# Attention items of 256 queries and two key tiles, two values accumulators in turn, and items that run on from one attention to the next

## The chip, the cores and the metric

The kernel runs on 8 cores of one Trainium2 chip, each with its own engines: TensorE (PE, matmuls; PEld is its weight load), VectorE (DVE), ScalarE (ACT), GpSimd (POOL) and SyncE (SP, which here only issues DMAs). The cores exchange nothing; each does its share of the rows. The metric is the device time of the slowest core in microseconds.

## The reference

Two layers (DEPTH 2) run over prompt tokens (16 sequences of 256) and over latent tokens (4 sequences of 2048, with 256 cached context keys each). The model width is 1024. Cut to what matters:

```python
def _attend(q, k, v):                      # 8 heads of 64, 2 key/value heads
        s = jnp.einsum('bqkgd,btkd->bkgqt', qblk, k).astype(jnp.float32) * scale
        p = jax.nn.softmax(s, axis=-1)
        return jnp.einsum('bkgqt,btkd->bqkgd', p.astype(v.dtype), v)
...
    xn = _rmsnorm(x, norm_g) * (1 + scl) + shift
    proj = xn @ w_in
    q, k, v, z_a, h_c, b_c, c_c, z_c, u_p, z_p = jnp.split(proj, SPLIT_IDX, axis=-1)
...
    attn = _attend(q, k_all, v_all) * jax.nn.silu(z_a)
    conv = b_c * _short_conv(c_c * h_c, conv_w, conv_b) * jax.nn.silu(z_c)
    pool = _pool_mix(u_p, pool_w, pool_scale) * jax.nn.silu(z_p)
    out = jnp.concatenate([attn, conv, pool], axis=-1) @ w_out
    return x + gate * out, k, v
```

Latent queries see 2048 + 256 keys (18 tiles of 128), prompt queries the 256 of their own sequence (2 tiles).

## The kernel before, in words

Each core has 512 prompt rows (two sequences) and one latent sequence half: it computes keys and values of all 2048 latent rows of its sequence in both layers, the queries of all four groups of 512 rows in layer 0 and of two groups in layer 1. That makes six latent attentions, in this order: S0[0], S0[1], S0[2], S0[3] (layer 0), S1[0], S1[1] (layer 1), called here the first to the sixth. The prompt attentions P0 and P1 run inside the second and the sixth.

An attention is a row of items. An item is one key tile of 128 keys against 512 queries of one head pair j (0 to 3; two heads, one per key/value head, sit in the lower and the upper 64 partitions). `scores` makes two matmuls of 512 columns with a contraction of 64, which fill PSUM banks 0 and 1 (line 947; line 955 for prompts, four matmuls of 256 columns); ScalarE takes the exponential of all 1024 columns into `pt`, a ring of three (line 1174); `values` makes eight matmuls with `pt` as weights and 65 columns of values (the 65th sums the probabilities, line 983) into banks 4 and 5. A latent head pair has 18 items, a prompt one 2. There are 72 items in an attention, 80 in the second and the sixth, 448 in all. TensorE's order within item n is: scores n, values n-1, then filler. The scores of item n wait for the exponential of item n-1, as there is one set of score banks. Only in the fifth attention (`PAIRED`) is there a second set, banks 2 and 3: there scores, values and filler go two items at a time.

Filler is all other work of the kernel: norms (N), key and value projections (KV, KT), queries (Q, QC, QT), gates (Z), convolution and pooling features (f, H, PO), output units (O, one row tile of 128 by 512 columns; OA is such a unit begun without the last head), modulation (MA, MT), final norms (F). The table `PROGRAM` lists it by attention in order; `spread` cuts the units into chunks (`CHUNKS`) and deals them out by their cost (`COST`) over the items from `LEAD` to the last minus `TAIL`, or up to an item named by ("by", n). All engines walk the same table, each doing its part of a unit. Filler matmuls take their PSUM banks from a ring: 6, 7, 2, 3, in the fifth attention 6 and 7 alone.

When a head pair ends, VectorE (`gated`, lines 1516 to 1538) takes reciprocals of the sums, multiplies (1530), multiplies by the gates (1538) into `att`; TensorE transposes that (`attended`, line 819) and VectorE copies it into `mix` (1435). The accumulator (banks 4 and 5) is free for the next head pair once line 1530 (for a part of a head, lines 1517 or 1524) has read it. The first and the fifth attention start before all keys are there: some heads run in two parts (`FIRST_KEYS`, `LAST_KEYS`). At the end of an attention `values` of the last item is issued before the next attention's first scores.

Output units: eight matmuls (861), a product with the gate (VectorE, 1444) and an addition to the residual rows (GpSimd 1708, in the sixth attention's right half VectorE 1448). Then for the last layer a square on ScalarE (1136), the root on GpSimd (1613, 1614), a product on VectorE (1454) and the store.

## Time and profile before

| | us |
|---|---|
| times of the two runs | 1071.22 and 1167.64, median 1119.43 |
| the profiled execution: own time | 1071.49 |
| the profiled execution: span of its slowest core (core 3) | 1069.9 |
| spans of the eight cores | 1060.1 to 1069.9 |
| mean granted TensorE clock of core 3 | 0.920 |

The profile is that of core 3. Its page gives busy times, the span in 40 slices, the chain of work that ended last and the costliest groups of instructions; the trace behind it answers by stretch, by line and in order of time. In the page's chain TensorE has 56% of the span, VectorE 13%, ScalarE 11%. The exponentials of the six attentions start at 126.3, 277.3, 464.9, 606.7, 757.6 and 884.1 us; the last one ends at 1044.6.

### The profile page before, as it was taken

The numbers are of one execution on the slowest core, as the hardware profiler recorded it, in microseconds if no ns is written. First come the engines' busy times: TensorE is split into PE (matmuls) and PEld (weight loads), VectorE is DVE, ScalarE is ACT, GpSimd is POOL, SyncE is SP. The second block draws the span as 40 slices with busy tenths as digits, with TensorE's granted clock in tenths as the row PEclk, the third lists the DMA queues.
The fourth block names the chain that finished last, engine by engine and source line by source line (L and its number), as shares of the span: only waits on it lengthen the run. The fifth ranks groups of instructions, "written<-read, shape, count | busy, mean of one in ns | idle before, by whom it ended". The sixth has DMA issues, their size and how long they took to land.

```text
span 1069.9 us, 20858 instructions; the slowest of 8 cores (1060.1 to 1069.9 us)
## 1 busy us (share of the span) xinstructions
PE 874.2 (82%) x7932; PEld 425.9 (40%) x7932; DVE 545.3 (51%) x964; ACT 630.9 (59%) x792; POOL 350.3 (33%) x407
## 2 busy tenths in 40 slices
PE   2447479899699989989988778678879889999994
PEld 0233244444354444434333344433445345444441
DVE  0136545566545767544635144453337375575546
ACT  0132676667465555657665756766577876666662
POOL 0216524034024235413420144242154232532414
PEclk9967799999899989999999589898899988999998
DMA  9797810305500000330233169304013001110102
GB/s 219 222 247 153 197 46 2 79 2 52 49 21 1 21 11 21 119 80 11 70 86 98 41 110 193 68 2 129 1 42 69 1 2 41 41 60 2 51 29 99
DMA packets 41299, 74.54 MB, mean 70 GB/s; under 512 B 8880, under 2 KB 17328, under 8 KB 41200
## 3 DMA queue, kind: packets, MB, share of 16 engines
q1 hardware_dynamic: 27600, 53.12, 16.6%
q0 software_dynamic: 13600, 20.09, 12.8%
q8 instruction: 64, 1.05, 0.4%
q14 instruction: 35, 0.29, 0.1%
HBM read 79.90 MB, written 9.45 MB: 84 GB/s over the span
## 4 chain that ended last, share of the span: by engine, by line
PE 56%; DVE 13%; ACT 11%; issue 7%; DMA 6%; POOL 4%; SPq 1%; DVEq 0%; ACTq 0%; POOLq 0%
PE pp L795 11%; PE pp L947 10%; PE pp L983 9%; PE pp L861 8%; ACT pt L1174 6%; PE pp L766 4%; PE pp L745 4%; DMA xb<-xs 3%; PE pp L704 3%; PE pp L661 2%; PE pp L681 2%; DVE R L1230 1%; DVE R L1325 1%; DVE R L1299 1%; DMA qg<-w_ada 1%
## 5 line engine op out<-in xcount | busy, mean ns | idle before, releaser
L1174 ACT ACTIVATE pt<-pp 128x1024 bf16<-128x1024 f32 x448 | 454.5, 1023 | 256.8 <-PE pp L947 240.5
L795 PE MATMUL pp<-xn,wi 128*128 128x512 bf16 x672 | 170.1, 387 | 1.6 <-DVE R L1407 0.6
L947 PE MATMUL pp<-qg,kv 64*128 64x512 bf16 x576 | 118.0, 406 | 42.6 <-ACT pt L1174 40.0
L983 PE MATMUL pp<-kv,pt 128*128 128x65 bf16 x2304 | 125.3, 199 | 7.7 <-DVE R L1530 4.1
L983 PEld LDWEIGHTS pp<-kv,pt 128*128 128x128 bf16 x2304 | 90.0, 100 | 77.8 <-issue 74.2
L1708 POOL TENSOR_TENSOR xb<-R,xb 128x512 f32<-128x512 f32 x60 | 76.1, 1275 | 89.0 <-DVE R L1444 87.4
L947 PEld LDWEIGHTS pp<-qg,kv 64*128 64x128 bf16 x576 | 27.9, 93 | 148.9 <-ACT pt L1174 88.2
L1628 POOL TENSOR_SCALAR ss<-ss 128x8 f32<-128x8 f32 x42 | 10.6, 252 | 219.3 <-DVE ss L1270 219.1
L795 PEld LDWEIGHTS pp<-xn,wi 128*128 128x128 bf16 x672 | 59.4, 99 | 57.1 <-issue 4.3
L1635 POOL TENSOR_TENSOR rs<-ss,half 128x8 f32<-128x8 f32 x42 | 70.8, 1687 | 9.0 <-POOL ss L1628 8.7
L1444 DVE TENSOR_TENSOR R<-pp,gbc 128x512 f32<-128x512 f32 x64 | 43.3, 687 | 53.4 <-PE pp L861 47.7
L1701 POOL TENSOR_TENSOR mixf<-R 128x512 bf16<-128x512 f32 (+1 forms) x16 | 18.4, 1152 | 153.7 <-DVE R L1407 153.7
L861 PE MATMUL pp<-wo,qg 128*128 128x512 bf16 x228 | 63.7, 391 | 5.6 <-DVE R L1444 4.5
L1230 DVE TENSOR_SCALAR R<-xb,rstd 128x1024 bf16<-128x1024 f32 x52 | 38.5, 799 | 50.2 <-POOL rstd L1614 43.9
L861 PE MATMUL pp<-wo,mixf 128*128 128x512 bf16 x228 | 62.9, 389 | 0.0
L745 PE MATMUL pp<-wi,xn 128*128 128x512 bf16 x224 | 59.4, 392 | 3.3 <-DVE xn L1245 1.7
L766 PE MATMUL pp<-wi,xn 128*128 128x512 bf16 x224 | 59.4, 395 | 0.0
L947 PE MATMUL pp<-qg,xb 64*128 64x512 bf16 x288 | 53.0, 402 | 6.4 <-ACT pt L1174 6.2
L681 PE MATMUL pp<-identb,R 128*128 128x128 bf16 x416 | 38.6, 258 | 23.7 <-DVE R L1230 23.7
L983 PE MATMUL pp<-xb,pt 128*128 128x65 bf16 x1152 | 55.2, 196 | 2.5 <-DVE xb L1524 1.4
L983 PEld LDWEIGHTS pp<-xb,pt 128*128 128x128 bf16 x1152 | 42.3, 99 | 34.3 <-issue 33.4
L1307 DVE CAST R<-pp 128x512 bf16<-128x512 f32 x32 | 22.0, 688 | 52.8 <-ACT R L1084 52.8
(193 smaller groups left out, 1291.7 us busy)
## 6 DMA issues: line engine op xcount, KB each, us to landing
wo<-w_ada SPq DMA_DIRECT2D x48, 256.0 KB, 5.5
qg<-w_ada SPq DMA_DIRECT2D x48, 256.0 KB, 4.3
xb<-xs SPq DMA_DIRECT2D x5, 2048.0 KB, 14.7
wi<-w_in POOLq DMA_DIRECT2D x2, 3072.0 KB, 33.3
wi<-w_in POOLq DMA_DIRECT2D x4, 1024.0 KB, 27.0
ys<-xb SPq DMA_DIRECT2D x8, 512.0 KB, 2.7
mixf<-rows POOLq DMA_DIRECT2D x14, 256.0 KB, 8.0
gbc<-gsc SPq DMA_DIRECT2D x6, 512.0 KB, 4.5
```

The costliest lines, as they stand in the source:

```text
L681: tr = first(e.transpose(bankb[b][:, kk * 512 + i * 128:kk * 512 + (i + 1) * 128], ybf[:, i, (2 * kp + kk) * 128:(2 * kp + kk + 1) * 128], ...
L745: mm = first(e.matmul(banks[b], lhsT=xn_of(t)[:, k, i * 128:(i + 1) * 128], rhs=wi[:, k, QO:QO + 512], start=(k == 0), stop=(k == 7)))
L766: mm = first(e.matmul(banks[b], lhsT=xn_of(t)[:, k, i * 128:(i + 1) * 128], rhs=wi[:, k, ZAO:ZAO + 512], start=(k == 0), stop=(k == 7)))
L795: mm = first(e.matmul(banks[b], lhsT=wi[:, k, FEATS[name]:FEATS[name] + 128], rhs=xn_of(t)[:, k, :], start=(k == 0), stop=(k == 7)))
L861: mm = first(e.matmul(banks[b], lhsT=(mix(t)[:, k, :] if k < 4 else feats(t, k - 4))[:, i * 128:(i + 1) * 128], rhs=wo[:, k, nn * 512:(nn ...
L947: mm = e.matmul(banks[st + ab], lhsT=KT[64 * ab:64 * ab + 64, kt * 128:(kt + 1) * 128], rhs=q[64 * ab:64 * ab + 64, j, :], start=True, sto ...
L983: mm = e.matmul(banks[4 + ab][:, 66 * i:66 * i + 65], lhsT=pt[:, idx % NPT, ab * 512 + i * 128:ab * 512 + (i + 1) * 128], rhs=V[:, vt, ab, ...
L1174: e.activation(out=pt[:, idx % NPT, :], in_=pp[:, st * 512:(st + 2) * 512], func=AF.Exp, scale=0.125)._wait_ge(*at("st", a, idx)).then_inc ...
L1230: e.tensor_scalar(out=ybf[:, i, :], in0=rows_of(t, i), scalar1=r[:, i:i + 1], scalar2=None, op0=ALU.mult).then_inc(*up("dve_yb", t, i))
L1444: e.tensor_tensor(out=R3[:, m % 2, :], in0=bank(t, "o", i, nn), in1=gbc[:, nn * 512:(nn + 1) * 512], op=ALU.mult).then_inc(*up("dve_om", t ...
L1635: e.tensor_tensor(out=rs[:, s, :], in0=ss[:, s, :], in1=half[:], op=ALU.pow).then_inc(*up("pool_rs", *key))
L1708: e.tensor_tensor(out=x, in0=R3[:, m % 2, :], in1=x, op=ALU.add)._wait_ge(*at("dve_om", t, i, nn)).then_inc(*up("pool_acc", t, i, nn))
```

## The change

An item is now two key tiles against 256 queries of a head pair (half h, row tiles 2h and 2h + 1): four score matmuls of 256 columns, one exponential of 1024 columns, eight values matmuls, all into one bank. `VALUE_BANKS` 4 and 5 take turns by segment. A latent head half has nine items, a prompt one has one; there are 448 items as before, and 64 head halves to gate instead of 32 heads, through two halves of `att`, `rcp` and R4 in turn. In an attention all four heads of half 0 come first, then those of half 1, so an attention can begin when the first two query tiles are there, and output units of row tiles 0 and 1 need half 0 only. There is one set of score banks everywhere (`AHEAD` 1) and four filler banks everywhere. Items are numbered through (`ITEMS`, `BASE`): the first scores of an attention precede the last values of the one before, and `LEAD` and `TAIL` are 0, so every item takes filler. The gated values of a head half are transposed two items after its end (`TURNED_AT`; one for prompts) instead of three. In the fifth and first attention the order of the head parts changes; in the first, item 24 is the first that needs all keys (item 32 before). The modulation matmuls inside the attentions go to two banks, and VectorE copies the first and adds the second. The last output units are dealt out anew.

```diff
+LEAD, TAIL = 0, 0
...
+AHEAD = 1
+SCORE_BANKS = ((0, 1), (2, 3))[0:AHEAD]
+VALUE_BANKS = (4, 5)
+FILLER_BANKS = (6, 7, 2, 3)
...
+    S0[1]: segments_of(S0[1], 0) + segments_of(P0, 0) + segments_of(P0, 1) + segments_of(S0[1], 1),
+    S0[2]: segments_of(S0[2], 0) + segments_of(S0[2], 1),
...
+    return [(s, t, j, h, kts[n:n + 2], n == 0, n + 2 == len(kts)) for s, (t, j, h, kts) in enumerate(SEGMENTS[a]) for n in range(0, len(kts), 2)]
...
+ITEMS = [(a,) + item for a in LATENT for item in attention_items(a)]
+BASE = {a: [x[0] for x in ITEMS].index(a) for a in LATENT}
...
+CLOSED = {g + AHEAD: (a, s) for g, (a, s, t, j, h, kts, first, last) in enumerate(ITEMS) if last}
+TURNED_AT = {}
+for _g, (_a, _s) in CLOSED.items():
+    if ends_head(_a, _s):
+        TURNED_AT.setdefault(_g + (1 if SEGMENTS[_a][_s][0][0] == "P" else 2), []).append(SEGMENTS[_a][_s][0:3])
...
-        ("f", S0[0], "zp0"), ("f", S0[0], "u1"), ("KT", K0[3]), ("by", 26), ("f", S0[0], "u0"), ("f", S0[0], "h0"), ("f", S0[0], "c0"),
+        ("f", S0[0], "zp0"), ("f", S0[0], "u1"), ("KT", K0[3]), ("by", 23), ("f", S0[0], "u0"), ("f", S0[0], "h0"), ("f", S0[0], "c0"),
...
-        ("f", S1[1], "zc1"), ("f", S1[1], "b1"), ("idle", 6), ("OA", S1[1], 0, 0), ("OA", S1[1], 0, 1), ("OA", S1[1], 1, 0), ("OA", S1[1], 1, 1)]),
-    (None, [("OA", S1[1], 2, 0), ("AT", S1[1], 3), ("F", P1, 3), ("O", S1[1], 0, 0), ("O", S1[1], 0, 1), ("O", S1[1], 1, 0), ("O", S1[1], 1, 1),
-        ("O", S1[1], 2, 0), ("OA", S1[1], 2, 1), ("O", S1[1], 2, 1), ("OA", S1[1], 3, 0), ("O", S1[1], 3, 0), ("F", S1[1], 0), ("O", S1[1], 3, 1),
-        ("F", S1[1], 1), ("F", S1[1], 2), ("F", S1[1], 3)]),
+        ("f", S1[1], "zc1"), ("f", S1[1], "b1"), ("O", S1[1], 0, 0), ("O", S1[1], 0, 1), ("O", S1[1], 1, 0), ("O", S1[1], 1, 1),
+        ("F", P1, 3), ("F", S1[1], 0), ("OA", S1[1], 2, 0), ("OA", S1[1], 2, 1), ("OA", S1[1], 3, 0)]),
+    (None, [("OA", S1[1], 3, 1), ("AT", S1[1], 3, 1), ("F", S1[1], 1), ("O", S1[1], 2, 0), ("O", S1[1], 2, 1), ("O", S1[1], 3, 0), ("O", S1[1], 3, 1),
+        ("F", S1[1], 2), ("F", S1[1], 3)]),
 ]
...
+            def scores(g):
+                a, s, t, j, h, kts, start, stop = ITEMS[g]
...
+                st = SCORE_BANKS[g % AHEAD][0]
+                wait_once(("dve_qt", t, 2 * h + 1))
...
+                for kk, kt in enumerate(kts):
+                    for ab in range(2):
+                        k0 = (2 * h + kt) * 128 if t[0] == "P" else kt * 128
+                        mm = e.matmul(banks[st + ab][:, kk * 256:(kk + 1) * 256], lhsT=KT[64 * ab:64 * ab + 64, k0:k0 + 128],
+                                      rhs=q[64 * ab:64 * ab + 64, j, h * 256:(h + 1) * 256], start=True, stop=True)
+                        if (kk, ab) == (0, 0) and before:
+                            mm._wait_ge(*at(*before[-1]))
+                mm.then_inc(*up("st", g))
+                freed[st] = freed[st + 1] = [("act_exp", g)]
...
+            def values(g):
+                a, s, t, j, h, kts, start, stop = ITEMS[g]
+                KT, V = kv_of(t)
+                b = VALUE_BANKS[SEGMENT_LIST.index((a, s)) % len(VALUE_BANKS)]
+                if start:
+                    wait(*freed[b])
...
+                for kk, kt in enumerate(kts):
+                    vt = 2 * h + kt if t[0] == "P" else kt
+                    for ab in range(2):
+                        for i in range(2):
+                            c = 66 * (2 * ab + i)
+                            x = ab * 512 + kk * 256 + i * 128
+                            mm = e.matmul(banks[b][:, c:c + 65], lhsT=pt[:, g % NPT, x:x + 128], rhs=V[:, vt, ab, 0:65],
+                                          start=(start and (kk, ab, i) == (0, 0, 0)), stop=(stop and (kk, ab, i) == (1, 1, 1)), skip_group_check=True)
+                mm.then_inc(*up("pv", g))
+                if stop:
+                    freed[b] = [("dve_o", a, s)]
+
...
-                for p in range(0, n, ahead):
-                    for idx in range(p, p + ahead):
-                        scores(idx)
-                    if p:
-                        for idx in range(p - ahead, p):
-                            values(idx)
-                    for idx in range(p, p + ahead):
-                        for _ in range(counts[idx]):
+                for p in range(0, n, AHEAD):
+                    g0 = BASE[a] + p
+                    for g in range(g0, g0 + AHEAD):
+                        scores(g)
+                    for g in range(g0, g0 + AHEAD):
+                        if g >= AHEAD:
+                            values(g - AHEAD)
+                        for _ in range(counts[g - BASE[a]]):
                             next(feed)
-                        if idx in turned:
...
+                        for x in TURNED_AT.get(g, ()):
+                            for _ in attended(*x):
...
-                for idx in range(n - ahead, n):
-                    values(idx)
...
-                for idx in range(n):
-                    if idx < NPT and items_before(a):
-                        wait(("pv",) + items_before(a))
...
-                    if a in PAIRED and idx % 2 and idx > 1:
-                        wait(("pv", a, idx - 3))
-                    st = 2 * (idx % 2) if a in PAIRED else 0
...
+                        st = SCORE_BANKS[g % AHEAD][0]
+                        e.activation(out=pt[:, g % NPT, :], in_=pp[:, st * 512:(st + 2) * 512], func=AF.Exp,
+                                     scale=0.125)._wait_ge(*at("st", g)).then_inc(*up("act_exp", g))
...
+                if kk == 0 or (l, n) in MODS_WHOLE:
+                    if m >= 0:
+                        wait(("acc", "mt") + MOD_ORDER[m])
+                    e.tensor_copy(out=strip(l, n), in_=bank("ma", l, n, 0))._wait_ge(*at("pe_ma", l, n, kk)).then_inc(*up("dve_mv", l, n, kk))
+                else:
+                    wait(("dve_mv", l, n, 0))
+                    e.tensor_tensor(out=strip(l, n), in0=bank("ma", l, n, 1), in1=strip(l, n),
+                                    op=ALU.add)._wait_ge(*at("pe_ma", l, n, 1)).then_inc(*up("dve_mv", l, n, 1))
...
+            def gated(a, s):
...
+                b = VALUE_BANKS[n % len(VALUE_BANKS)]
+                o = banks[b][:, 0:264].rearrange("p (v i d) -> p v i d", v=2, i=2)
+                last = [g for g, x in enumerate(ITEMS) if x[0:2] == (a, s)][-1]
+                e.wait_ge(*at("pv", last))
...
+                p = HEADS.index((t, j, h)) % 2
+                for x in heads_before((t, j, h)):
+                    wait(("dve_at",) + x, ("acc", x[0], "at") + x[1:])
...
+                e.wait_ge(*at("dve_rc", t, j, h))
+                t1 = R4[:, 256 * p:256 * (p + 1)].rearrange("p (v i d) -> p v i d", v=2, i=2)
+                m = e.tensor_tensor(out=t1, in0=src, in1=rcp[:, p].unsqueeze(3).to_broadcast([128, 2, 2, 64]), op=ALU.mult)
+                if whole_segment(t, kts):
+                    m.then_inc(*up("dve_o", a, s))
...
```

The order of instructions, as the built programs have it, at three places. On TensorE, at the handover from the second to the third attention (L947 or L950 scores, L983 or L980 values, L795 or L805 filler matmuls of the convolution features, L805 before or L815 now a pooling matmul). Before:

```order
549 L947 MATMUL pp<-qg,kv 128x512 x2
550 L983 MATMUL pp<-kv,pt 128x65 x8
551 L795 MATMUL pp<-xn,wi 128x512 x6
552 L947 MATMUL pp<-qg,kv 128x512 x2
553 L983 MATMUL pp<-kv,pt 128x65 x16
554 L947 MATMUL pp<-qg,kv 128x512 x4
555 L983 MATMUL pp<-kv,pt 128x65 x8
556 L795 MATMUL pp<-xn,wi 128x512 x6
557 L947 MATMUL pp<-qg,kv 128x512 x2
```

and now:

```order
560 L950 MATMUL pp<-qg,kv 128x256 x4
561 L980 MATMUL pp<-kv,pt 128x65 x8
562 L805 MATMUL pp<-xn,wi 128x512 x2
563 L815 MATMUL pp<-R,pwb 128x512
564 L805 MATMUL pp<-xn,wi 128x512 x2
565 L950 MATMUL pp<-qg,kv 128x256 x4
566 L980 MATMUL pp<-kv,pt 128x65 x8
567 L805 MATMUL pp<-xn,wi 128x512 x6
568 L950 MATMUL pp<-qg,kv 128x256 x4
569 L980 MATMUL pp<-kv,pt 128x65 x8
570 L805 MATMUL pp<-xn,wi 128x512 x6
571 L950 MATMUL pp<-qg,kv 128x256 x4
```

Before, the last two values groups stand together, scores of two items follow each other and three items in a row have no filler between them; now each item has scores, values and filler.

On TensorE, in the fifth attention, where queries and gates of the next group are projected (L745 and L766 before, L755 and L776 now). Before:

```order
1101 L947 MATMUL pp<-qg,xb 128x512 x4
1102 L983 MATMUL pp<-xb,pt 128x65 x16
1103 L766 MATMUL pp<-wi,kv 128x512 x6
1104 L819 MATMUL pp<-identb,att 128x128 x4
1105 L947 MATMUL pp<-qg,xb 128x512 x4
1106 L983 MATMUL pp<-xb,pt 128x65 x16
1107 L745 MATMUL pp<-wi,kv 128x512 x4
1108 L947 MATMUL pp<-qg,xb 128x512 x4
```

and now:

```order
1196 L950 MATMUL pp<-qg,xb 128x256 x4
1197 L980 MATMUL pp<-xb,pt 128x65 x8
1198 L755 MATMUL pp<-wi,kv 128x512 x2
1199 L776 MATMUL pp<-wi,kv 128x512 x2
1200 L950 MATMUL pp<-qg,xb 128x256 x4
1201 L980 MATMUL pp<-xb,pt 128x65 x8
1202 L776 MATMUL pp<-wi,kv 128x512 x2
1203 L950 MATMUL pp<-qg,xb 128x256 x4
1204 L980 MATMUL pp<-xb,pt 128x65 x8
1205 L776 MATMUL pp<-wi,kv 128x512 x2
1206 L950 MATMUL pp<-qg,xb 128x256 x4
1207 L980 MATMUL pp<-xb,pt 128x65 x8
```

Before, two items' scores (x4) and values (x16) stand together, with the filler of both behind them; now every item stands alone, with two to four filler matmuls.

On TensorE, behind the last scores (L830 transposes the last head half, L835/L845 or L854/L864 are begun and ended output units, L861 whole ones). Before:

```order
1432 L947 MATMUL pp<-qg,xb 128x512 x2
1433 L983 MATMUL pp<-xb,pt 128x65 x16
1434 L835 MATMUL pp<-wo,qg 128x512 x3
1435 L835 MATMUL pp<-wo,mixf 128x512 x4
1436 L819 MATMUL pp<-identb,att 128x128 x4
1437 L845 MATMUL pp<-wo,qg 128x512 x5
1438 L835 MATMUL pp<-wo,qg 128x512 x3
1439 L835 MATMUL pp<-wo,mixf 128x512 x4
1440 L845 MATMUL pp<-wo,qg 128x512
1443 L845 MATMUL pp<-wo,qg 128x512
1444 L861 MATMUL pp<-wo,qg 128x512 x4
1445 L861 MATMUL pp<-wo,mixf 128x512 x4
```

and now:

```order
1588 L950 MATMUL pp<-qg,xb 128x256 x4
1589 L980 MATMUL pp<-xb,pt 128x65 x8
1590 L854 MATMUL pp<-wo,qg 128x512
1591 L854 MATMUL pp<-wo,mixf 128x512 x4
1592 L854 MATMUL pp<-wo,qg 128x512 x3
1593 L854 MATMUL pp<-wo,mixf 128x512 x4
1594 L980 MATMUL pp<-xb,pt 128x65 x8
1595 L830 MATMUL pp<-identb,att 128x128 x2
1596 L864 MATMUL pp<-wo,qg 128x512 x4
```

On VectorE at the same place (L1527/L1532 reciprocal, L1444/L1450 gate product, L1448/L1454 addition, L1454/L1460 final product). Before:

```order
743 L1454 SCALAR_TENSOR_TENSOR xb<-xb,rstd 128x1024
744 L1444 TENSOR_TENSOR R<-pp,gbc 128x512 x2
745 L1448 TENSOR_TENSOR xb<-R,xb 128x512
746 L1444 TENSOR_TENSOR R<-pp,gbc 128x512 x2
747 L1448 TENSOR_TENSOR xb<-R,xb 128x512
748 L1444 TENSOR_TENSOR R<-pp,gbc 128x512 x2
749 L1448 TENSOR_TENSOR xb<-R,xb 128x512
750 L1444 TENSOR_TENSOR R<-pp,gbc 128x512
751 L1454 SCALAR_TENSOR_TENSOR xb<-xb,rstd 128x1024
752 L1444 TENSOR_TENSOR R<-pp,gbc 128x512
753 L1448 TENSOR_TENSOR xb<-R,xb 128x512
754 L1454 SCALAR_TENSOR_TENSOR xb<-xb,rstd 128x1024 x3
```

and now:

```order
906 L1532 RECIPROCAL rcp<-pp 128x4
907 L1535 TENSOR_TENSOR R<-pp,rcp 128x256
908 L1543 TENSOR_TENSOR att<-R,qg 128x2x2x64
909 L1441 COPY qg<-pp 128x256
910 L1460 SCALAR_TENSOR_TENSOR xb<-xb,rstd 128x1024
911 L1450 TENSOR_TENSOR R<-pp,gbc 128x512 x2
912 L1454 TENSOR_TENSOR xb<-R,xb 128x512
913 L1450 TENSOR_TENSOR R<-pp,gbc 128x512 x2
914 L1454 TENSOR_TENSOR xb<-R,xb 128x512
915 L1460 SCALAR_TENSOR_TENSOR xb<-xb,rstd 128x1024 x2
```

Behind the last head, eight output units remained for VectorE before and four remain now; on TensorE the last whole unit behind a bank wait is gone.

## Rows read from the trace of the kernel before

**Rows 1.** The page: busy us (share of the span) and number of instructions

```profile
PE 874.2 (82%) x7932; PEld 425.9 (40%) x7932; DVE 545.3 (51%) x964; ACT 630.9 (59%) x792; POOL 350.3 (33%) x407
```

**Rows 2.** By stretches: busy us by engine, granted clock, DMA share, GB/s

```profile
606.00:757.00 151.00, 115.34 (x1131) 59.27 (x1130) 65.46 (x111) 98.45 (x123) 50.53 (x54) 0.86 0.45 89
757.00:883.00 126.00, 109.28 (x1145) 54.77 (x1145) 65.37 (x117) 91.53 (x116) 47.31 (x57) 0.93 0.13 24
883.00:1045.00 162.00, 155.45 (x1359) 72.02 (x1357) 93.67 (x162) 105.53 (x128) 53.82 (x64) 0.98 0.11 37
```

**Rows 3.** Timeline (start, us, engine, line), second attention, a full item

```profile
450.02 0.39 PE L947 MATMUL pp<-qg,kv 64*128 64x512 bf16 x2
...
450.34 0.42 PE L983 MATMUL pp<-kv,pt 128*128 128x65 bf16 x8
...
450.60 1.46 PE L795 MATMUL pp<-xn,wi 128*128 128x512 bf16 x6
...
451.99 0.39 PE L947 MATMUL pp<-qg,kv 64*128 64x512 bf16 x2
```

**Rows 4.** Timeline, handover into the third attention

```profile
464.85 1.02 ACT L1174 ACTIVATE pt<-pp 128x1024 bf16<-128x1024 f32 x1 [0.93 <-PE pp L947]
...
465.93 0.39 PE L947 MATMUL pp<-qg,kv 64*128 64x512 bf16 x2 [1.12 <-ACT pt L1174]
...
466.36 1.02 ACT L1174 ACTIVATE pt<-pp 128x1024 bf16<-128x1024 f32 x1 [0.49 <-PE pp L947]
```

**Rows 5.** Timeline, fifth attention: score matmuls of two pairs of items

```profile
866.40 0.61 PE L947 MATMUL pp<-qg,xb 64*128 64x512 bf16 x4
...
868.83 0.61 PE L947 MATMUL pp<-qg,xb 64*128 64x512 bf16 x4
```

**Rows 6.** Groups by line: values matmuls; busy, mean ns, idle before and releasers

```profile
L983 PE MATMUL pp<-kv,pt 128*128 128x65 bf16 x2304 | 125.3, 199 | 7.7 <-DVE R L1530 4.1 <-ACT pt L1174 3.1 <-DVE mixf L1517 0.4
...
L983 PE MATMUL pp<-xb,pt 128*128 128x65 bf16 x1152 | 55.2, 196 | 2.5 <-DVE xb L1524 1.4 <-ACT pt L1174 0.8 <-DVE R L1530 0.2
...
L983 PE MATMUL pp<-kvp,pt 128*128 128x65 bf16 x128 | 7.0, 200 | 2.6 <-DVE R L1530 2.4 <-issue 0.2
```

**Rows 7.** Timeline, ScalarE at the handover into the sixth attention

```profile
884.10 1.02 ACT L1174 ACTIVATE pt<-pp 128x1024 bf16<-128x1024 f32 x1 [2.76 <-PE pp L947]
```

**Rows 8.** By stretches, seven microseconds around that handover

```profile
880.00:887.00 7.00, 4.72 (x54) 3.38 (x53) 6.51 (x14) 3.07 (x3) 0.00 (x0) 0.50 0.00 1
```

**Rows 9.** Timeline, second attention, items of prompt P0

```profile
363.12 0.39 PE L955 MATMUL pp<-qg,kvp 64*128 64x256 bf16 x4
...
363.45 0.42 PE L983 MATMUL pp<-kv,pt 128*128 128x65 bf16 x8
...
368.52 1.89 PE L795 MATMUL pp<-xn,wi 128*128 128x512 bf16 x8
```

**Rows 10.** Timeline, from the last exponential on

```profile
1043.55 1.02 ACT L1174 ACTIVATE pt<-pp 128x1024 bf16<-128x1024 f32 x1 [0.73 <-PE pp L947]
...
1049.26 1.28 DVE L1444 TENSOR_TENSOR R<-pp,gbc 128x512 f32<-128x512 f32 x2
...
1051.76 1.28 DVE L1444 TENSOR_TENSOR R<-pp,gbc 128x512 f32<-128x512 f32 x2
...
1057.48 1.89 PE L861 MATMUL pp<-wo,qg 128*128 128x512 bf16 x4 [4.49 <-DVE R L1444]
...
1061.75 0.69 DVE L1448 TENSOR_TENSOR xb<-R,xb 128x512 f32<-128x512 f32 x1
```

**Rows 11.** Groups by line: score weight loads, and transposes of gated values

```profile
L947 PEld LDWEIGHTS pp<-qg,kv 64*128 64x128 bf16 x576 | 27.9, 93 | 148.9 <-ACT pt L1174 88.2 <-issue 58.2
...
L819 PE MATMUL pp<-identb,att 128*128 128x128 bf16 x128 | 13.5, 233 | 2.4 <-DVE att L1538 1.9 <-DVE qg L1335 0.5
```

**Rows 12.** Groups by line: VectorE casts from PSUM of 512 and 256 columns

```profile
L1307 DVE CAST R<-pp 128x512 bf16<-128x512 f32 x32 | 22.0, 688 | 52.8 <-ACT R L1084 52.8
...
L1261 DVE CAST R<-pp 128x256 bf16<-128x256 f32 x16 | 6.7, 422 | 43.5 <-ACT xb L1073 30.7 <-ACT kv L1073 12.7
```

419 lines of the change are left out of this document (181 added, 238 removed).

## The prediction

> **What bounds the kernel now.** I read the page's busy times first. TensorE is busy 82% of the 1069.9 us span, ScalarE 59%, VectorE 51% [rows 1]: TensorE leads, but it is not always full. The view by stretches puts this in place: in the fifth attention TensorE works 109.28 of 126 us, in the sixth 155.45 of 162 [rows 2]. So the kernel must be read item by item, from the timeline.
>
> A full item (two score matmuls, eight values matmuls, six filler matmuls) starts at 450.02 and the next at 451.99: 1.97 us, with 0.32 us from scores to values, 0.26 us of values and the rest filler [rows 3]. Nothing waits there: TensorE is the bound. An item with no filler is bound by the loop through the single set of score banks instead: exponentials start at 464.85 and 466.36, 1.51 us apart, while TensorE is idle 1.12 us for ScalarE's exponential [rows 4]. So an item costs the larger of 1.51 us and 0.67 us plus its filler, where 0.67 is 1.97 minus six matmuls of 0.216 (a group of eight takes 1.89 us, one of six 1.46 [rows 3, 9]: 0.215 apiece). Up to about 0.86 us of filler, four matmuls, is free. The fifth attention alone has two sets of score banks; there two items with six filler matmuls take 2.43 us (866.40 to 868.83 [rows 5]), where two separate items with four and two would take 3.02.
>
> What TensorE waits for beside the exponential: to begin values while VectorE still reads the accumulator, 4.1 + 0.4 + 1.4 + 0.2 + 2.4 = 8.5 us in all [rows 6]; and the ends of each attention, below.
>
> **The change, part by part.** The sum is made against the profiled execution, 1071.5 us by its own time and 1069.9 by its span. The median of the two times shown, 1119.4, lies halfway between two far apart, 1071.2 and 1167.6; my forecast belongs to the lower.
>
> 1. Handovers, filler. Before, the first and last item of each attention have no filler and the accumulator is drained between them; now all items take filler and the next attention's first scores precede the last values. Twelve items were empty, each with room for 0.86 us that costs nothing. Where the other items are TensorE-bound this is time won: eight items (first to third and sixth attention), 8 x 0.86 = 6.9. The fourth and fifth have many light items already and win little. I take -6 (bounds 0 and -10).
>
> 2. Handovers, drain. At the handover into the third attention ScalarE idles 0.93 us ahead of the exponential at 464.85, with its own 1.02 that is 1.95 instead of 1.51, so 0.44 lost; into the sixth it idles 2.76 us ahead of 884.10, which makes 3.78, 2.27 lost [rows 4, 7]. The five handovers, these two the smallest and the largest, come to 4.7. They go: -4.7.
>
> 3. Handovers, clock. In the seven microseconds around the handover into the sixth attention, where TensorE stood idle in turns, the granted clock is 0.50, the lower of the two levels (1.2 GHz), throughout [rows 8]. TensorE works 4.72 us of it, and at 2.4 GHz that would be half, 2.4 us less. If all five handovers were like it and all idle went, that is 11 at most, and 0 at least. Other stalls cause such drops too, so I take -5.
>
> 4. Two accumulators in turn. The 8.5 us of accumulator waits go if VectorE has one more segment of time to read. With four-item-or-longer segments that is sure; in the prompt heads a segment is now one item. I take -7 (0 to -8.5).
>
> 5. The tail. Before, after the last exponential (start 1043.55, 1.02 us long) VectorE drains eight output units; it starts them at 1049.26, needs 2.50 us per row tile (two products and an addition: 1049.26 to 1051.76), but the last addition begins at 1061.75 and ends at 1062.44, since TensorE waits 4.49 us for a bank and only then, at 1057.48, runs the last unit's matmuls [rows 10]. Now four units run inside the attention and four remain, all begun ahead: two row tiles, 1049.26 + 5.0 = 1054.3, less about 0.6 for smaller gating operations. 1062.4 - 53.7 gives -8.7. What follows (square, rstd, final product, store) is as before. For this, 25 more matmuls stand ahead of the last exponential (32 + 21 against 28), each 0.216: +5.4.
>
> 6. Fifth attention with one set of score banks. In its last 30 items 29 have no more than four filler matmuls. As pairs they took 2.43 each, now 2 x 1.51 = 3.02: 15 x 0.59 = +8.9; eleven light items earlier add at most 2. The filler gets four banks instead of two, which takes some bank waits away. I take +7 (bounds +3 and +25; the upper one is the length of the fourth attention, 151 us for as many items with one set of banks, less the fifth's 126 [rows 2]).
>
> 7. Score matmuls in halves. The count of columns stays; weight loads double from two to four per item. The prompt items already have this form: 363.12 to 363.45, 0.33 us to the first values against 0.32 [rows 9, 3]. 432 items by 3 to 10 ns: +1.5. Weight loads of the 64-row form take 93 ns each on their own row [rows 11]; if one more pair per item lay open, it would be 432 x 0.093 = +40, a rival below. The Trainium skill (TensorE: Matmul & The Clock Gate, LDWEIGHTS) puts a load at columns over 1.2, about 107 ns for 128 columns however few rows it has, and lets it overlap running matmuls only where row groups differ; as the second pair reuses the row groups of the first, that reading gives an estimate of 432 x 0.107 = +46. This case's prompt rows disagree with it.
>
> 8. VectorE. 64 head halves instead of 32 heads. A 256-column cast from PSUM takes 0.42 us against 0.69 for 512 [rows 12]: half the columns cost 0.61 of the price. A head's two gating products and its copy are priced as three such casts (2.07 us, and 2.5 in halves), with a short reciprocal more it is 0.6 us a head, so 32 x 0.6 = 19 us more on an engine that idles half the time. It is hidden behind TensorE in most items; if the cover were gone it costs 19. The transposes of a head are also asked for two items after its end instead of three, and eight prompt segments follow each other item by item. I take +4 (0 to +19). The modulation's second copy (an addition, eight more) hides likewise.
>
> 9. Keys of the last group are needed at item 24 of the first attention instead of 32, and their work is pressed into 23 items from 26: +1 (0 to +4).
>
> Sum: -6 -4.7 -5 -7 -8.7 +5.4 +7 +1.5 +4 +1 = -12.5. From 1071.5 that is 1059.
>
> **The rivals.**
> (a) The handovers' clock and the accumulators bring their full worth (-11, -8.5), the fillers' four banks cancel half of part 6 (+3), VectorE hides all: -6 -4.7 -11 -8.5 -8.7 +5.4 +3 +1.5 = -29, so 1042. For it: waits and clock drops cluster at these places. Against: the fourth attention's granted clock averages 0.86 over 151 us [rows 2], so most of its lower stretches are far from a handover.
> (b) The fifth attention falls to its upper bound: -12.5 + 18 = +5.5, so 1077, no change. For it: two sets of banks also hide ScalarE's other work. Against: TensorE has only 109 us of work there.
> (c) Slower: TensorE meets VectorE at every head half. Place: the transposes of the gated values, now 64 groups; price: the waits of a late gate, 1.9 us in all now [rows 11], but 0.6 us and more apiece if VectorE lags by one operation. 64 x 0.6 = +38 gives 1097. It decides from 0.53 us apiece, (21 + 12.5)/64. Against it: the order leaves two whole items, 3 us or more, for 1.3 us of gating. For it: VectorE is busy 545.3 us, 51% of the span [rows 1], and that in bursts.
> (d) Open weight loads, part 7: -12.5 + 40 - 1.5 = 1097 as well. The prompt rows speak against it.
> (e) The gains don't arrive: idle merely moves from handovers into other waits. That is -0 to -4: 1069.
>
> **How the numbers follow.** My forecast (1052 to 1066) 0.40; (a) 0.27; (e) 0.12; (b) 0.10; (c) 0.09; (d) 0.02. Of the forecast's own spread a tenth lies under 1050. Two per cent, about what a measurement of this kernel can tell from no change, is 1050 and 1093. Faster: (a) and a little of the forecast, 0.32. Slower: (c) and (d), 0.11. Same: 0.57. The range, 1037 to 1080, takes in (a) with some excess, (b), (e), and leaves out (c), (d) and the far end of (a).
>
> **What would show it.** Handovers: exponentials no more than 2.0 us apart across them and granted clock at full there. Accumulators: TensorE's waits for VectorE ahead of values under 1.5 us in all. Tail: about 17 us from the end of the last exponential to the end of the span instead of 25.3. Fifth attention: 130 to 136 us instead of 126 and exponentials 1.51 us apart in its last thirty items. Scores: 0.33 us to the first values. VectorE: about 565 us busy, and the transposes' waits for the gated values under 4 us. I am wrong if the sum of TensorE's waits for VectorE grows, or if the granted clock in the fifth attention falls under 0.9 because TensorE idles a little in every item.

## The result, and the profile after

The changed kernel is slower: 1097.1 us median against 1071.1 us on the same chip, a ratio of 1.0238 with a 95% interval of 1.0206 to 1.0269. I had forecast 1059 us (range 1037 to 1080), so the miss is 38 us, and it lies outside the range. The profiled execution spans 1095.2 us where the one before spans 1069.9, so the two traces can be laid side by side. In some executions the cores of one die show a lower granted clock and take some per cent longer, whatever the kernel, and the ratios, here and below, are made without those.

The page of the changed kernel: busy us and instructions by engine, then the groups of the values matmuls, of the score matmuls and of the transposes (busy, mean ns, idle before and who ended it).

```profile
PE 891.0 (81%) x8796; PEld 439.1 (40%) x8796; DVE 569.7 (52%) x1120; ACT 635.8 (58%) x792; POOL 349.0 (32%) x407
...
L980 PE MATMUL pp<-kv,pt 128*128 128x65 bf16 x2304 | 126.5, 199 | 0.0
L950 PE MATMUL pp<-qg,kv 64*128 64x256 bf16 x1152 | 118.6, 286 | 42.5 <-ACT pt L1176 40.2 <-issue 0.8 <-DVE qg L1341 0.6
L980 PE MATMUL pp<-xb,pt 128*128 128x65 bf16 x1152 | 62.9, 198 | 0.0
L950 PE MATMUL pp<-qg,xb 64*128 64x256 bf16 x576 | 58.6, 283 | 20.4 <-ACT pt L1176 20.1
...
L980 PE MATMUL pp<-kvp,pt 128*128 128x65 bf16 x128 | 7.4, 204 | 0.0
```

```profile
L830 PE MATMUL pp<-identb,att 128*128 128x128 bf16 x128 | 19.0, 235 | 11.2 <-DVE att L1543 6.7 <-DVE R L1413 2.0 <-DVE R L1383 1.3
```

VectorE is busy 569.7 us (545.3 in [rows 1]); I had said 565. No row of values matmuls waits any more, where [rows 6] show 12.8 us of waits. But the transposes (line 830; 819 before) wait 11.2 us instead of 2.4 [rows 11]. Of the 11.2 only 6.7 are waits for the gated values, and on this core they fall on three of the 64 head halves; the rest are waits until VectorE has read the PSUM bank that the transposes are to take (lines 1413 and 1383 read banks of features).

The same stretches as in [rows 2], by the attentions' own bounds, fourth to sixth: busy us by engine, granted clock, DMA share, GB/s.

```profile
608.60:761.80 153.20, 115.68 (x1274) 61.08 (x1274) 69.26 (x129) 98.66 (x124) 50.53 (x54) 0.86 0.43 88
761.80:902.90 141.10, 121.24 (x1297) 59.09 (x1296) 67.80 (x140) 95.49 (x117) 46.78 (x57) 0.91 0.11 22
902.90:1076.40 173.50, 161.41 (x1507) 75.61 (x1505) 104.78 (x204) 106.83 (x131) 59.49 (x70) 0.98 0.11 38
```

By the exponentials' starts the fifth attention takes 141.1 us on this core where it took 126.5 before, and the sixth 173.5 where it took 159.4: 29 us in two attentions, more than the whole loss. The scores of these two (`qg,xb`) wait 20.4 us, nearly all for the exponential, where they waited 6.4; the row of the kernel before:

```profile
L947 PE MATMUL pp<-qg,xb 64*128 64x512 bf16 x288 | 53.0, 402 | 6.4 <-ACT pt L1174 6.2
```

**Two tables for all that follows**, worked out from the trace of all eight cores, since single cores differ by several us in the fourth and fifth attention. The first gives the length of each attention, from its first exponential's start to the next attention's (the sixth to the last exponential's start), mean of the cores. The second sorts TensorE's time from the first exponential on: each matmul's start to the next start is compared with the usual (lower quartile) distance for that pair of shapes at full clock. Up to the usual distance it is **work**; what is longer while the granted clock is at its lower level is **lower clock**, up to once the work; the rest is a **wait**, named by the matmul that stands behind it: scores (they wait for the exponential), values (the accumulator), or filler (mostly VectorE). Waits under 0.45 us ahead of filler count as work, and so does the whole distance of a pair of shapes that never occurs at full clock: in the changed kernel that hides one wait of 2.6 us for VectorE ahead of the first filler of the first attention. The usual distances are each kernel's own, so small differences of work between two kernels depend on them.

```
length, us            start    1st    2nd    3rd    4th    5th    6th  after   sum
before                125.8  151.1  187.4  141.2  146.3  127.0  159.7   26.5  1065.0
changed               123.6  152.8  191.9  138.9  148.3  141.2  173.4   18.8  1089.0

TensorE, us            work  lower clock  scores  values  filler
before                778.3         34.3    41.4    16.9    57.6
changed               791.0         39.2    52.3     4.5    63.9
changed - before      +12.7         +4.9   +10.9   -12.4    +6.3
```

The values' waits went as planned, and everything else grew. From the first exponential on the changed kernel takes 26.2 us more; the five columns hold 22.4 of them, and most of the rest lies behind the last matmul.

The end of the span, timeline of VectorE (start, us, line, operation, and the idle before it with its releaser): the last exponential starts at 1076.35.

```profile
1079.75 0.18 DVE L1532 RECIPROCAL rcp<-pp 128x4 f32<-128x4 f32 x1 [3.58 <-PE pp L980]
...
1082.91 1.28 DVE L1450 TENSOR_TENSOR R<-pp,gbc 128x512 f32<-128x512 f32 x2
...
1086.72 1.26 DVE L1454 TENSOR_TENSOR xb<-R,xb 128x512 f32<-128x512 f32 x1
```

The output units' last addition ends at 1087.98, 11.6 us behind that exponential's start; before it was 18.9 us, 1062.44 less 1043.55 [rows 10]. The end shrank from 26.5 to 18.8 us, as forecast.

### The profile page after: what moved, and what is told of

Same layout as the page of the kernel before. It is cut to its first block, busy times and chain, and to the rows that moved or that the text cites. A ratio compares the mean times of both kernels' runs of the same rounds, so it can differ in the third digit from the quotient of the medians.

```text
span 1095.2 us, 23062 instructions; the slowest of 8 cores (1083.2 to 1095.2 us)
## 1 busy us (share of the span) xinstructions
PE 891.0 (81%) x8796; PEld 439.1 (40%) x8796; DVE 569.7 (52%) x1120; ACT 635.8 (58%) x792; POOL 349.0 (32%) x407
## 4 chain that ended last, share of the span: by engine, by line
PE 60%; ACT 13%; DVE 10%; issue 6%; DMA 6%; POOL 3%; SPq 1%; DVEq 0%; another core or an unknown queue 0%; ACTq 0%; POOLq 0%
PE pp L805 12%; PE pp L950 11%; PE pp L980 10%; PE pp L875 8%; ACT pt L1176 8%; PE pp L776 4%; PE pp L755 4%; DMA xb<-xs 3%; PE pp L714 3%; PE pp L671 2%; DVE R L1236 2%; PE pp L691 2%; ACT junk L1048 1%; ACT xn L1059 1%; SPq L1857 1%
## 5 line engine op out<-in xcount | busy, mean ns | idle before, releaser
L805 PE MATMUL pp<-xn,wi 128*128 128x512 bf16 x672 | 172.9, 388 | 0.5 <-DVE qg L1341 0.5
L950 PE MATMUL pp<-qg,kv 64*128 64x256 bf16 x1152 | 118.6, 286 | 42.5 <-ACT pt L1176 40.2
L980 PE MATMUL pp<-kv,pt 128*128 128x65 bf16 x2304 | 126.5, 199 | 0.0
L980 PEld LDWEIGHTS pp<-kv,pt 128*128 128x128 bf16 x2304 | 91.0, 100 | 65.8 <-issue 65.8
L950 PEld LDWEIGHTS pp<-qg,kv 64*128 64x128 bf16 x1152 | 33.3, 95 | 145.0 <-ACT pt L1176 88.9
L805 PEld LDWEIGHTS pp<-xn,wi 128*128 128x128 bf16 x672 | 58.2, 99 | 52.7 <-issue 4.5
L950 PE MATMUL pp<-qg,xb 64*128 64x256 bf16 x576 | 58.6, 283 | 20.4 <-ACT pt L1176 20.1
L1450 DVE TENSOR_TENSOR R<-pp,gbc 128x512 f32<-128x512 f32 x64 | 43.7, 688 | 56.9 <-PE pp L875 45.2
L875 PE MATMUL pp<-wo,qg 128*128 128x512 bf16 x240 | 67.1, 387 | 3.2 <-POOL mixf L1712 2.7
L875 PE MATMUL pp<-wo,mixf 128*128 128x512 bf16 x240 | 66.8, 385 | 0.0
L776 PE MATMUL pp<-wi,xn 128*128 128x512 bf16 x224 | 63.5, 417 | 2.9 <-DVE R L1450 2.9
L755 PE MATMUL pp<-wi,xn 128*128 128x512 bf16 x224 | 60.1, 396 | 4.5 <-ACT xn L1059 2.6
L980 PE MATMUL pp<-xb,pt 128*128 128x65 bf16 x1152 | 62.9, 198 | 0.0
L980 PEld LDWEIGHTS pp<-xb,pt 128*128 128x128 bf16 x1152 | 45.2, 100 | 32.1 <-issue 31.9
## 6 DMA issues: line engine op xcount, KB each, us to landing
wi<-w_in POOLq DMA_DIRECT2D x4, 1024.0 KB, 26.5
```

What stands on the lines that cost most here:

```text
L755: mm = first(e.matmul(banks[b], lhsT=xn_of(t)[:, k, i * 128:(i + 1) * 128], rhs=wi[:, k, QO:QO + 512], start=(k == 0), stop=(k == 7)))
L776: mm = first(e.matmul(banks[b], lhsT=xn_of(t)[:, k, i * 128:(i + 1) * 128], rhs=wi[:, k, ZAO:ZAO + 512], start=(k == 0), stop=(k == 7)))
L805: mm = first(e.matmul(banks[b], lhsT=wi[:, k, FEATS[name]:FEATS[name] + 128], rhs=xn_of(t)[:, k, :], start=(k == 0), stop=(k == 7)))
L875: mm = first(e.matmul(banks[b], lhsT=(mix(t)[:, k, :] if k < 4 else feats(t, k - 4))[:, i * 128:(i + 1) * 128], rhs=wo[:, k, nn * 512:(nn ...
L950: mm = e.matmul(banks[st + ab][:, kk * 256:(kk + 1) * 256], lhsT=KT[64 * ab:64 * ab + 64, k0:k0 + 128], rhs=q[64 * ab:64 * ab + 64, j, h * ...
L980: mm = e.matmul(banks[b][:, c:c + 65], lhsT=pt[:, g % NPT, x:x + 128], rhs=V[:, vt, ab, 0:65], start=(start and (kk, ab, i) == (0, 0, 0)), ...
```

## Experiments

Every ratio is to the kernel before on the same chip, with its 95% interval. To the changed kernel's 1.0238 it compares across chips, so the first entry measures that kernel again.

**The changed kernel again.**

> The changed kernel once more, as the reference on this chip for the other three. Expected: a ratio of 1.024 to the kernel before, with the lengths of the attentions within 1 us of those of its first profile on the mean of the cores (152.8, 191.9, 138.9, 148.3, 141.2, 173.4), the fourth and fifth, which hold most of the light items and of the lower clock, within 3.

Measured: 1.0249 (1.0189 to 1.0308); lengths 152.2, 192.2, 139.8, 149.7, 144.8, 173.3, sum 1095.9. The ratio repeats. The fifth attention differs by 3.6 us between these two executions, and by 4.7 over the four profiles below and here whose fifth attention is the same code (141.2, 144.8, 143.0, 145.9), so smaller differences there mean nothing; the second and the sixth repeat within 0.3.

### The fifth attention

```diff
-PAIRED = (S1[0],)
+PAIRED = ()
```

> The kernel before, with one set of score banks and four filler banks in the fifth attention too, and nothing else changed. This prices that part alone. My prediction gave it +7 us (bounds +3 and +25). Theory A: +13 to +15, so 1085 us against 1071, the fifth attention 140 us. Rival B: +7 or less, 1078, so that the rest of what the fifth attention lost comes from the other parts of the change.

Measured: 1.0153 (1.0105 to 1.0201). Only the fifth attention changed its length, 127.0 to 142.1 us; the other five stayed within 1.3. This is the first stretch of the explanation, and it needs no other part of the change: one set of score banks costs 15 us there. TensorE's waits in that stretch, profiled core of this run (total, times, longest):

```profile
PE pp L947 <- ACT pt L1174: 16.8, 25, 3.9
PE pp L681 <- DVE R L1230: 2.6, 1, 2.6
```

By the second table, in this attention: work 100.6 to 111.9, waits for the exponential 6.0 to 16.4, lower clock 5.0 to 8.5, waits ahead of filler down from 13.2 to 4.2. The 11 us of work are an upper bound, since the usual distances are each kernel's own. Items that nothing delays give a direct price: two single items with six filler matmuls each take 2 x 1.966 us, a pair with twelve takes 3.722 (medians of 737 items and of 32 pairs at full clock, kernel before, all cores). That is 0.21 us a pair, 7.6 us in 36 pairs, and it fits that four score matmuls and sixteen values matmuls in a row have half the changeovers of single items. The longer waits for the exponential fit that the pairs bridged ScalarE's other work; that was not tested by itself.

Then the reverse: the changed kernel with pairs in the fifth attention.

```diff
-AHEAD = 1
-SCORE_BANKS = ((0, 1), (2, 3))[0:AHEAD]
+PAIRED = (S1[0],)
+SCORE_BANKS = ((0, 1), (2, 3))
...
-                    ring_banks[0] = FILLER_BANKS
+                    ring_banks[0] = (6, 7) if a in PAIRED else FILLER_BANKS
```

Two scores go ahead of two values there, and the score banks are 0 to 3.

> The changed kernel, with the fifth attention alone run in pairs again: two sets of score banks, two scores ahead of two values, two filler banks. Theory A (pairing is worth what the fifth attention lost): it shrinks from 141 us to about 128, TensorE's own work in it from 114 to about 105 us and its waits for the exponential from 13 to about 5, and the whole from 1097 to 1084. Rival B (the fifth attention lost its time to late VectorE work and a lower clock, whatever the banks): it stays above 137 us, the whole above 1092.

Measured: 1102.2 and 1104.1 us, too few for an interval, against a median of 1076.6 for the kernel before on the same chip, so a ratio near 1.024; the fifth attention takes 146.2 us on the mean. These are the numbers of rival B, but not with its cause. TensorE's work there did fall to 102.7 us and its waits for the exponential to 4.0, but its waits ahead of filler grew to 28.3. Most of them are waits for VectorE to read one of two filler banks (same view, same attention): the first row below is one, the queries' matmuls (772) wait until VectorE has read the gates' bank (1364). The third is not, it is the transposes of the norm that wait for its rows (1252).

```profile
PE pp L772 <- DVE qg L1364: 3.9, 1, 3.9
PE pp L967 <- ACT pt L1192: 3.8, 6, 1.0
PE pp L708 <- DVE R L1252: 2.7, 1, 2.7
```

With the heads in halves, two filler banks serve twice as many groups of transposes. One accumulator less gives a third filler bank (against the run before):

```diff
+def value_bank(a, s):
+    return 4 if a in PAIRED else VALUE_BANKS[SEGMENT_LIST.index((a, s)) % 2]
...
-                    ring_banks[0] = (6, 7) if a in PAIRED else FILLER_BANKS
+                    ring_banks[0] = (6, 7, 5) if a in PAIRED else FILLER_BANKS
```

> The fifth attention in pairs, as in the run before with two filler banks, but with one accumulator there and the other's bank given to the filler, which makes three. With two filler banks its TensorE waited 33 us ahead of filler there (13 in the kernel before) and it took 146 us. Theory P (it is the banks: transposes of twice as many head halves take turns in two banks, and a bank is free only when VectorE has read it): the waits ahead of filler fall to about 20 us, the attention to 134, the whole to a ratio of 1.017. Rival Q (VectorE is late in the pairs whatever the banks): the fifth attention stays at 142 us or more.

Measured: 1.0200 (1.0164 to 1.0237), fifth attention 136.2 us. The filler's waits fell to 6.6 us, and 14.9 us of waits for the one accumulator came in their place. So it was the banks, and not a late VectorE whatever the banks; but one accumulator costs what theory P had left out. In both splits that were run, the eight banks are short: two sets of scores, two accumulators and enough filler banks don't fit, and each choice pays at another place. The kernel before pays least; that its whole heads close an accumulator half as often is the likely reason, not a tested one.

### The accumulators

```diff
-VALUE_BANKS = (4, 5)
+VALUE_BANKS = (4,)
```

> The changed kernel, with one bank of accumulators instead of two in turn. The prediction gave the two accumulators 7 us, and with the drain at the five ends 11.7; TensorE's waits ahead of values fell from 16.9 to 4.5 us on the mean of the cores. Theory: 10 to 12 us slower than the changed kernel, ratio 1.034. Rival (the time comes back as waits for VectorE ahead of filler, as VectorE is as late either way): no more than 3 us slower, ratio 1.024 to 1.027.

Measured: 1.0548 (1.0510 to 1.0585), three times the expected loss and outside both theories. The waits ahead of values are 45.9 us on the mean, against 4.5 with two and 16.9 in the kernel before. Its values rows:

```profile
L980 PE MATMUL pp<-kv,pt 128*128 128x65 bf16 x2304 | 128.4, 200 | 29.5 <-DVE R L1535 20.0 <-DVE mixf L1521 7.2 <-DVE mixf L1529 2.0
L980 PE MATMUL pp<-xb,pt 128*128 128x65 bf16 x1152 | 62.6, 198 | 7.3 <-DVE R L1535 4.2 <-DVE xb L1529 3.1
```

The second accumulator is thus mostly spent on a cost that the same change makes: halves close twice as often, and drain between two items of one head. Of its 41 us the kernel sees 12.

### First and last items

In the changed kernel the ends without filler again, run on two chips:

```diff
-LEAD, TAIL = 0, 0
+LEAD, TAIL = 1, 1
```

> The changed kernel, with the first and the last item of each attention without filler again (the two accumulators and the scores that run on across the ends stay). If filler in these items wins what the prediction said, this costs +6 us and some of the clock: 1103 to 1108. Rival: the stalls at the ends are set by work that the others wait for, so that filler put there only arrives earlier and waits: within 2 us of 1097. Waits of TensorE for VectorE in front of filler would then fall by some us from 66.

> The changed kernel with the first and last item of each attention without filler, again, now beside the changed kernel itself. In its first run the lengths of five attentions stayed within 1.4 us and only the fifth grew, by 8.5 us. If that holds, 3 to 8 us slower than the changed kernel, all of it in the fifth attention. Rival (the fifth attention's length varies from chip to chip by this much): no difference.

Measured: 1.0250 (1.0210 to 1.0290) and 1.0241 (1.0192 to 1.0290), as the changed kernel. The sums of the lengths, 1098.5 and 1092.6, enclose that of the changed kernel's second run. Only the fifth attention is longer each time (149.7 and 146.8), the second time by 2 us against the changed kernel on the same chip, which is within its scatter. The reverse in the kernel before:

```diff
-LEAD, TAIL = 1, 1
+LEAD, TAIL = 0, 0
```

> The kernel before with filler in the first and last item of every attention too, the accumulator still drained at the ends. The prediction gave this alone 6 us. Theory F: 4 to 8 us faster than the kernel before, ratio 0.993 to 0.996. Rival G (the filler that is taken from later items comes to wait for VectorE, or to work that is bound by something else): within 2 us, ratio 0.998 to 1.002, the sixth attention, where nearly all items are bound by TensorE, shorter by under 1 us.

Measured: 1.0081 (1.0048 to 1.0114), slower, which neither theory had. The second attention gained 2.6 us, the sixth 0.2, the first lost 7.3 and the fifth 4.9. In the first attention TensorE's waits ahead of filler grew from 8.5 to 14.4 us: keys and queries come up one item earlier, and VectorE has not got to them. Filler in the empty items brings nothing where the filler's own inputs are the limit, and in the sixth attention, which I had called bound by TensorE, it brought nothing either.

### The end of the kernel

```diff
-        ("f", S1[1], "zc1"), ("f", S1[1], "b1"), ("O", S1[1], 0, 0), ("O", S1[1], 0, 1), ("O", S1[1], 1, 0), ("O", S1[1], 1, 1),
-        ("F", P1, 3), ("F", S1[1], 0), ("OA", S1[1], 2, 0), ("OA", S1[1], 2, 1), ("OA", S1[1], 3, 0)]),
+        ("f", S1[1], "zc1"), ("f", S1[1], "b1"), ("F", P1, 3), ("idle", 6)]),
```

The four O units stand behind the last item instead.

> The changed kernel, with the four output units of its last item group's first half (eight units of matmuls by eight) taken out of the sixth attention and put behind its end, and the three units begun ahead taken out too. Theory T (the sixth attention lost 13.7 us by what was moved into it: 25 matmuls, 5.4 us, and the waits of units that stand right behind their inputs): its length falls from 173.4 to about 163, and the end after the last exponential grows from 18.8 to 30 us or more; the whole stays within 5 us of the changed kernel's ratio of 1.024. Rival H (the sixth attention lost its time to the waits at the transposes of the head halves and in front of the features): it stays above 169 us.

Measured: 1.0195 (1.0160 to 1.0229). The sixth attention takes 160.0 us instead of 173.4, the rest 31.7 instead of 18.8: 13.4 won and 12.9 lost. What the tail saves is paid for in front of it nearly one for one, since TensorE has no room in the sixth attention: 53 matmuls of 0.216 us are 11.4 of the 13.4 us. Of the waits ahead of filler only one came with the units moved in, 2.7 us in which an output unit stands right behind its features, which GpSimd makes. In the sixth attention of the changed kernel, waits of TensorE (total, times, longest):

```profile
PE pp L875 <- POOL mixf L1712: 2.7, 1, 2.7
PE pp L691 <- DVE R L1236: 2.5, 1, 2.5
PE pp L830 <- DVE R L1383: 1.3, 1, 1.3
PE pp L805 <- DVE R L1413: 1.2, 1, 1.2
```

The first is gone in this run and the other three stay. By the waits of 0.45 us and more, on the mean of the cores, filler waits 9.2 us there in the changed kernel, 6.5 in this run and 0.5 in the kernel before.

### VectorE late at the transposes and in the sixth attention

Where is TensorE held? In the fourth attention it waits 3.39 us for the gated values, timeline of TensorE:

```profile
709.42 0.59 PE L776 MATMUL pp<-wi,xn 128*128 128x512 bf16 x2
713.40 0.37 PE L830 MATMUL pp<-identb,att 128*128 128x128 bf16 x2 [3.39 <-DVE att L1543]
```

and VectorE in the same microseconds:

```profile
705.58 2.94 DVE L1305 TENSOR_TENSOR R<-R,mixf 128x128 bf16<-128x128 bf16 x4 [0.17 <-DVE R L1282]
708.62 0.43 DVE L1308 TENSOR_TENSOR R<-R 128x512 bf16<-128x512 bf16 x1
708.97 0.69 DVE L1282 TENSOR_TENSOR R<-R,rs 128x512 bf16<-128x512 bf16 x1
709.83 1.73 DVE L1331 TENSOR_TENSOR R<-R,mixf 128x256 bf16<-128x256 bf16 x2 [0.17 <-DVE R L1282]
711.65 0.45 DVE L1335 TENSOR_TENSOR R<-R 128x512 bf16<-128x512 bf16 x1
712.03 0.17 DVE L1532 RECIPROCAL rcp<-pp 128x4 f32<-128x4 f32 x1
712.30 0.42 DVE L1535 TENSOR_TENSOR R<-pp,rcp 128x256 f32<-128x256 f32 x1
712.83 0.42 DVE L1543 TENSOR_TENSOR att<-R,qg 128x256 bf16<-128x256 f32 x1
```

The gating is the last three rows, 1.2 us. Ahead of it stand 6.5 us in one piece, the rotation of the keys (1305, 1308) and of a row tile of queries (1331, 1335). VectorE takes its instructions in order, so a head half that closes in this stretch waits for it. The Trainium skill (TensorE: Matmul & The Clock Gate, Architectural detail: the array is 16× 32×32, not 1× 128×128) calls this queue strictly first in, first out; the rows agree. Three ways to relieve it were tried. First, less work in total: the second product on one column in 64 only, so the kernel leaves out nearly all of the gate. VectorE is busy 555.0 us instead of 569.7, 14.7 less.

```diff
-                t1 = R4[:, 256 * p:256 * (p + 1)].rearrange("p (v i d) -> p v i d", v=2, i=2)
+                t1 = att[:, 2 * p:2 * p + 2, :].rearrange("p i (v d) -> p v i d", v=2)
...
-                e.tensor_tensor(out=att[:, 2 * p:2 * p + 2, :].rearrange("p i (v d) -> p v i d", v=2), in0=t1, in1=g,
+                e.tensor_tensor(out=t1[:, :, :, 0:1], in0=t1[:, :, :, 0:1], in1=g[:, :, :, 0:1],
```

> The changed kernel, with the attended values' second product (by the gate) left out but for one column in 64, so VectorE does some 19 us less, about what the halves of the heads added; the transposes come after the first product. The gate is missing from the result. Theory C (the 16 us more that TensorE waits in front of filler come from VectorE's added work): it gains 8 us or more, 1089 or below, and the waits in the second and sixth attention fall by half. Rival D (they come from where the work now stands in the order, not from VectorE's load): 0 to 3 us, 1094 to 1097.

Measured: 1.0213 (1.0149 to 1.0277), which can't be told from the changed kernel. The first, second, third and sixth attention, whose lengths repeat best (657.0 and 657.5 us in the changed kernel's two runs), came to 654.3. So 14.7 us less load, of the 24 that the change added, win 3 us at most; the transposes' waits came from 12.6 to 11.6. Second, a shorter chain: one operation for three, without the normalisation. It takes load away too: VectorE is busy 534.5 us, less than the 545.3 of the kernel before.

```diff
-                    freed[b] = [("dve_o", a, s)]
+                    freed[b] = [("dve_at", t, j, h) if whole_segment(t, SEGMENTS[a][s][3]) else ("dve_o", a, s)]
...
+                if whole_segment(t, kts):
+                    g = ga(t)[:, 2 * h:2 * h + 2, :].rearrange("p i (v j d) -> p v i j d", v=2, j=4)[:, :, :, j, :]
+                    e.tensor_tensor(out=att[:, 2 * p:2 * p + 2, :].rearrange("p i (v d) -> p v i d", v=2), in0=src, in1=g,
+                                    op=ALU.mult).then_inc(*up("dve_at", t, j, h))
+                    return
```

> The changed kernel, with the gating of a whole head half made one VectorE operation instead of three in a row (no reciprocal, no normalisation: the product of the accumulator with the gate alone), so 0.48 us instead of 1.3 us for 54 of 64 halves. The normalisation is missing from the result. Leaving out most of one product alone did nothing before. Theory C (the chain of three stands in VectorE's queue and makes the transposes and the features behind it late): TensorE's waits ahead of transposes fall from 12.5 to 5 us or less, those in the sixth attention ahead of features from 3 to 1, the whole by 6 to 12 us, ratio 1.013 to 1.018. Rival B (VectorE is late because of the long bursts of other work ahead of the gating, which this leaves as they are): transposes still wait 9 us or more, the ratio stays above 1.020.

Measured: 1.0192 (1.0152 to 1.0232). The transposes' waits fell only from 12.6 to 10.3 us, those ahead of features in the sixth attention from 3.0 to 1.1, and that attention from 173.4 to 171.3. The four steady attentions came to 651.8. So chain and load together have a part, 5 to 6 us; 3.6 of it lie in the second and sixth attention, where the prompt's head halves follow one another item by item. With less work on VectorE than in the kernel before, the kernel is still 1.0192 times as long: the added load is not what makes it slower. Third, order: the transposes one item later.

```diff
-        TURNED_AT.setdefault(_g + (1 if SEGMENTS[_a][_s][0][0] == "P" else 2), []).append(SEGMENTS[_a][_s][0:3])
+        _near = any(x[0][0] == "P" for x in SEGMENTS[_a][_s + 1:_s + 2])
+        TURNED_AT.setdefault(_g + (1 if SEGMENTS[_a][_s][0][0] == "P" else 2 if _near else 3), []).append(SEGMENTS[_a][_s][0:3])
```

> The changed kernel, with the transposes of a head half asked for three items after its end instead of two (two are kept for the half ahead of the prompt's and one in the prompt's). TensorE's waits for the gated values ahead of transposes are 12.6 us on the mean of the cores now, 1.9 before. Theory C (they are late because the gating, three operations in a row of 1.2 us, stands behind bursts of other VectorE work, and one item more lets it catch up): these waits fall to 6 us or less and the whole by 3 to 6 us, ratio about 1.019. Rival D (VectorE is late as a whole there, so another wait takes the place): the ratio stays at 1.023 or more.

Measured: 1.0146 (1.0101 to 1.0191), more than expected: some 9 us by the ratios, across chips. By the yardstick used for the two runs before, the four steady attentions, it is 2.5 us (654.8), no more than the lighter gate won; the fourth attention, which is not one of them, takes 146.5 us instead of 148.3 and 149.7. What did change clearly are the waits. The transposes' waits fell from 12.6 to 7.4 us, in the fourth attention from 3.6 to nothing. The rows of the three runs, lighter gate, one operation, later transposes (the line numbers shift with the edits):

```profile
L830 PE MATMUL pp<-identb,att 128*128 128x128 bf16 x128 | 18.7, 232 | 10.2 <-DVE att L1543 6.0 <-DVE R L1413 1.8 <-DVE R L1383 1.3
```

```profile
L830 PE MATMUL pp<-identb,att 128*128 128x128 bf16 x128 | 18.6, 231 | 9.1 <-DVE att L1534 3.4 <-DVE att L1548 1.7 <-DVE R L1383 1.3
```

```profile
L831 PE MATMUL pp<-identb,att 128*128 128x128 bf16 x128 | 18.4, 229 | 6.5 <-DVE att L1544 2.1 <-DVE R L1414 2.0 <-DVE R L1384 1.3
```

The wait for the gated values themselves, 6.7 us in the changed kernel, is 6.0 with less load, 5.1 with the shorter chain and 2.1 with one more item of lead, on the mean of the cores too. The waits for a bank beside it hardly move.

Then the sixth attention's own places, the prompt's first transposes (2.5 us) and the last output units, which wait 2.7 us for GpSimd's features:

```diff
-    (S1[1], [("idle", 2), ("N", P1, 0),
+    (S1[1], [("idle", 8), ("N", P1, 0),
...
-        ("f", S1[1], "b1"), ("O", S1[1], 0, 0),
+        ("f", S1[1], "b1"), ("idle", 6), ("O", S1[1], 0, 0),
```

> The changed kernel, with two idle entries in the sixth attention's plan: the prompt's first transposes come about one item later, and the last group's first output units less close behind their inputs. TensorE waits 2.5 and 2.9 us there. Theory P (these waits are a matter of place): both go and the sixth attention takes 168 to 169 us instead of 173.4, ratio 1.019 to 1.021. Rival W (the idle entries only move the same waiting, since items then carry more filler elsewhere): 172 us or more.

Measured: 1.0222 (1.0178 to 1.0266), the sixth attention 174.1 us. Theory P fell: the wait ahead of the first transposes went from 2.5 to 0.9, and that of the output units for GpSimd from 2.7 to 1.6, but the transposes of gated values (1.4 to 2.8), the keys' matmuls (0.6 to 1.7) and the scores (2.9 to 3.9) wait longer for it. Both orders together:

> Both repairs by order alone, transposes three items after the half's end and the spread sixth attention, with the fifth attention in single items as in the changed kernel. If they add up: 5 to 9 us faster than the changed kernel, ratio 1.015 to 1.019. If one wait only takes the place of another: under 3 us, ratio above 1.021.

Measured: 1.0153 (1.0109 to 1.0197). It differs from the run before only in the later transposes, on the same chip, and that is 7 us, by the ratios and by the four steady attentions (659.2 to 652.4); the intervals overlap a little. Over the later transposes alone it adds nothing by the ratio. And all repairs, with the pairs and three filler banks:

> The changed kernel with what the runs point to: the fifth attention in pairs with three filler banks (5 us), transposes one item later outside it (3 us), and in the sixth attention the prompt's first transposes and the last item's output units spread a little later (2.5 and 2.7 us of waits there). If the gains add up: 10 to 13 us faster than the changed kernel, ratio 1.012 to 1.015, still slower than the kernel before. Rival (a wait that goes is followed by the next one in VectorE's queue): under 6 us.

Measured: 1.0167 (1.0104 to 1.0230), sixth attention 175.7. The parts don't add: behind the pairs the values wait 4.6 us in the sixth attention. No version tried beats the kernel before.

## Why the prediction was wrong

Step by step, with the numbers of the prediction's parts.

1. Handovers, filler: -6 said, 0 measured in one kernel and +8.7 (1.0081) in the other. This step failed. I priced an empty item as free room; but filler is a fixed list, and what it stands on (VectorE's output) does not come earlier. Into the sixth attention the two exponentials at the handover came closer, 1.9 us apart instead of 3.5 (mean of the cores), but the next two stand 5.4 apart: the filler now in the first item is transposes that wait for VectorE. Three steps of the row of exponentials together take 10.1 us where they took 9.4.
2. and 4. Drain and accumulators: -4.7 and -7 said, -12.4 measured in the values' waits. Right in size as waits; no run tells how much of it reached the time. What I had not seen is that the change needs the second accumulator merely to keep its place: with one, the halves wait 29 us more than the whole heads did before.
3. Clock at the handovers: -5 said, +4.9 measured over the kernel. Wrong in sign. At the handovers themselves part of it came: in the seven microseconds around each, the clock was at its lower level for 0.28, 0.28, 0.99, 0.45 and 0.67 of the time before, and for 0.01, 0.00, 0.83, 0.23 and 0.80 now (mean of the cores), 5.6 us less in all, and worth at most half of that. It was lost again elsewhere: at the lower level were 12.8 us of the first attention and are 20.5, in the fifth 14.5 and 21.6, in the sixth 5.3 and 8.9. The stall into the fourth attention stayed as it was: exponentials 5.69 us apart in both, with four statistics of 1.06 us on ScalarE between them. The fifth attention, now idle a little in each item, spends 8.4 instead of 5.0 us in lower clock; I had named that as a sign of being wrong, and its granted clock is 0.91 for 0.93.
5. Tail: -8.7 and +5.4 said; -7.7 and +4.1 (TensorE's work in the sixth attention, 152.0 to 156.1) measured. Right.
6. Fifth attention: +7 said with a bound at +25, +15 measured alone. The mechanism was right and the size off. I counted only the last thirty items' rhythm (exponentials 1.51 us apart there, as said). Left out were TensorE's changeovers, 7.6 to 11 us, which the fuller items feel, and the waits for the exponential in the other items, 10 us more with one set of banks.
7. Scores in halves: +1.5 said. A full item with six filler matmuls takes 1.975 us where it took 1.966, and 0.325 us from scores to values where it was 0.322 (medians at full clock, all cores). That is 9 ns an item, inside the 3 to 10 of the prediction and near its upper end, so +4. The Trainium skill (TensorE: Matmul & The Clock Gate, LDWEIGHTS and The mechanism), read as the prediction did, would have the second pair's loads open, an estimate of +46; the changed kernel's items disagree with that reading as the prompt's did.
8. VectorE: +4 said, bound +19. The waits ahead of filler grew by 7.1, 2.0 and 1.7 us in the second to fourth attention and by 9.6 in the sixth. In the first they are level, once the 2.6 us that the table counts as work are added to its -2.2. That makes +20 to +21. (In the fifth and behind the last exponential they fell, mostly by the four filler banks and the shorter tail, so the whole column grew by 6.3 only.) This is the other step that failed. The work was near its price (24 us against 19), the cover was not: I asked how much VectorE idles, and not what stands ahead of the gating and of the banks' readers when TensorE needs them. The order that I called ample, two whole items or 3 us, is shorter than a 6.5 us burst; but only 4.8 us of the 20 are later gated values (6.7 against 1.9).
9. Keys earlier: +1 said; the first attention grew by 1.7 and its start came 2.2 earlier. Nothing to see.

Of the 38 us missed, the first and third step hold about 16, the fifth attention 7 to 8, VectorE 16; they overlap, since the fifth attention's lower clock is in two of them, and so is filler that waits for VectorE in a first item. Rival (c) had the right time and the right place to look, but not the price: the transposes wait 10.7 us more than before and not 38, which is 0.17 us a half where its deciding point was 0.53, and less than half of it is the late gate that (c) named. Rival (b) was closest to a true part: the fifth attention near its bound.

What stays open: why VectorE is late at most of these places. In the sixth attention 2.7 of the 9 us came with the units moved in (GpSimd's features), 2.4 are the transposes in the first item, which had no filler before, and 2 go with the gating's chain; VectorE's added load is not behind them (8.6 us of the 9.2 are left with the lighter gate). What runs on there differs from before at every item, and moving single units moved the waits along. That a general lateness of VectorE's queue is behind the rest is argued, not shown.

## What to carry to other kernels

An item with free room is a gain only if work that could fill it is ready: undo or apply that part alone before counting on it. When work units are split in two, price three things apart: the added load (here nearly harmless), the handovers that double (here a second accumulator's worth), and the lead that each result has over the longest burst ahead of it in a queue taken in order. One more item of lead took 4.6 of the 6.7 us of waits for gated values, and 15 us less load took 0.7; in time the lead won 2.5 to 9 us, by the measure taken, and the lighter load 3 at most. And when buffers are fixed in number, a second set for one use must be priced together with the use that it is taken from.

## What was not expected of the hardware

A pair of items costs TensorE less than two single ones even where nothing waits: 3.722 against 3.932 us for twelve filler matmuls in both, about 0.1 us an item. Single items show where: by [rows 3] the sixth filler matmul starts at 450.60 + 5 x 0.216 = 451.68 and the scores at 451.99, 0.31 us later, where filler follows filler at 0.216; from the scores to the values it is 0.32 us for 512 columns. A VectorE product of 256 columns from PSUM takes 425 ns (line 1535) where one of 512 takes 692 (line 1530 of the kernel before):

```profile
L1535 DVE TENSOR_TENSOR R<-pp,rcp 128x256 f32<-128x256 f32 x54 | 22.9, 425 | 5.8 <-DVE rcp L1532 0.3
```

```profile
L1530 DVE TENSOR_TENSOR R<-pp,rcp 128x512 f32<-128x512 f32 x27 | 18.7, 692 | 2.8
```

By these two, each instruction carries some 160 ns that halving does not halve (2 x 425 less 692). The Trainium skill (Perfetto Trace Analysis, Optimizing Scalar/DVE Operations) gives a fixed cost of about 125 ns for VectorE on PSUM and advises larger operations where the engine is saturated; the two rows agree in kind, with a somewhat larger cost.
